# Recurrences: turned copies of X for the transpose of the inverse

**Profiler page.** The page is one execution under the profiler, slowest core; times in us unless marked ns, Lnnn a source line. Parts: engine busy times, 40 slices in busy tenths (PEclk is TensorE's granted clock), DMA queues, the critical chain, the costliest instruction groups (busy, mean ns, idle before and its releaser), DMA issues. The chain is left out here.

```text
span 3200.1 us, 36095 instructions
## 1 busy us (share of the span) xinstructions
PE 2844.3 (89%) x14309; PEld 2383.2 (74%) x14309; DVE 1561.3 (49%) x1580; ACT 1132.2 (35%) x1294; POOL 637.4 (20%) x551
## 2 busy tenths in 40 slices
PE   6997979999989986999879979998899199999993
PEld 5885758888868764888768969996678178888882
DVE  5897142222233443000023956664331489898986
ACT  5113031111122224121123523333122177878783
POOL 1000242222200004222102225555320201010102
PEclk9998999999999997999889978998898599999996
DMA  3111192212134402332131232221321399999995
GB/s 107 46 33 27 29 387 77 79 64 74 53 131 138 148 30 75 97 98 72 53 116 55 74 108 71 65 57 60 123 81 46 133 385 416 412 416 415 412 411 229
DMA packets 252240, 472.02 MB, mean 148 GB/s; under 512 B 16081, under 2 KB 178241, under 8 KB 226769
## 3 DMA queue, kind: packets, MB, share of 16 engines
q1 hardware_dynamic: 222016, 360.75, 31.8%
q0 software_dynamic: 21328, 78.48, 6.1%
q10 hardware_dynamic: 8769, 31.10, 2.4%
HBM read 378.73 MB, written 91.56 MB: 147 GB/s over the span
## 5 line engine op out<-in xcount | busy, mean ns | idle before, releaser
L3015 DVE TENSOR_TENSOR ex_w_lo<-xT,ex_w_hi 128x2048 fp32r<-128x2048 f32 x132 | 302.2, 2290 | 60.9 <-ACT ex_w_hi L2955 56.4
L102 PE MATMUL ps<-hT_hi,ff_w_hi 128*128 128x512 f32 x704 | 276.4, 393 | 14.5 <-POOL hT_lo L218 14.5
L2955 ACT ACTIVATE ex_w_hi<-xT 128x2048 fp32r<-128x2048 f32 x132 | 252.9, 1916 | 102.1 <-PE ps L104 57.8
L104 PE MATMUL ps<-hT_hi,ff_w_lo 128*128 128x512 f32 x704 | 274.9, 390 | 0.0
L103 PE MATMUL ps<-hT_lo,ff_w_hi 128*128 128x512 f32 x704 | 274.9, 390 | 0.0
L102 PE MATMUL ps<-ex_w_hi,ex_X_hi 128*128 128x512 f32 x528 | 210.8, 399 | 7.0 <-DVE ex_X_lo L3020 7.0
L104 PE MATMUL ps<-ex_w_hi,ex_X_lo 128*128 128x512 f32 x528 | 207.7, 393 | 0.0
L103 PE MATMUL ps<-ex_w_lo,ex_X_hi 128*128 128x512 f32 x528 | 207.0, 392 | 0.0
L102 PE MATMUL ps<-hT_hi,ga_w_hi 128*128 128x512 f32 x448 | 176.6, 394 | 2.8 <-POOL hT_lo L218 2.8
L103 PE MATMUL ps<-hT_lo,ga_w_hi 128*128 128x512 f32 x448 | 176.2, 393 | 0.0
L104 PE MATMUL ps<-hT_hi,ga_w_lo 128*128 128x512 f32 x448 | 175.9, 393 | 0.0
(11 more groups left out here) (463 smaller groups left out, 6787.7 us busy)
## 6 DMA issues: line engine op xcount, KB each, us to landing
xT<-in_w_up_dram SPq DMA_DIRECT2D x66, 1024.0 KB, 9.1
ex_raw<-in_w_gate_dram SPq DMA_DIRECT2D x64, 1024.0 KB, 8.9
xT<-in_w_down_dram SPq DMA_DIRECT2D x64, 1024.0 KB, 9.5
scr_y<-ff_zero POOLq DMA_DIRECT2D x1, 24576.0 KB, 76.9
dn_w<-in_w_down_dram SPq DMA_DIRECT2D x44, 512.0 KB, 3.7
scr_y<-ex_yo POOLq DMA_DIRECT2D x33, 512.0 KB, 8.3
ga_w<-in_w_in_dram SPq DMA_DIRECT2D x28, 512.0 KB, 4.0
ff_w<-in_w_gate_dram SPq DMA_DIRECT2D x22, 512.0 KB, 3.9
```

The source lines that it names most:

```text
L102: pe.matmul(out, w_hi, x_hi, start=start, stop=False)
L104: return pe.matmul(out, w_lo, x_hi, start=False, stop=stop)
L2955: act.activation(w.hi[:, n % PART, :], raw[n % RAW], ACT.Copy).then_inc(rounded, 1)
L3015: dve.tensor_tensor(w.lo[:, n % PART, :], raw[n % RAW], w.hi[:, n % PART, :], ALU.subtract).then_inc(split, 1)
```

**Starting point.**

| | us |
|---|---|
| median of 3 runs | 3206.33 (3206.12 to 3207.98) |
| profiled execution, its own time | 3201.76 |
| its span | 3200.1 |
| PE busy | 2844.3 (89%) |
| DVE busy | 1561.3 (49%) |
| ACT busy | 1132.2 (35%) |
| POOL busy | 637.4 (20%) |

**Computes.**

```python
def gdn_chunk(S, inp):
    ...
    ratio = jnp.exp(jnp.where(incl, G[..., :, None] - G[..., None, :], -jnp.inf))
    L = jnp.where(strict, beta[..., :, None] * ratio * jnp.einsum('bhtk,bhsk->bhts', k, k), 0.0)
    rhs = jnp.concatenate([beta[..., None] * v, (beta * jnp.exp(G))[..., None] * k], axis=-1)
    sol = lax.linalg.triangular_solve(jnp.eye(C, dtype=L.dtype) + L, rhs,
                                      left_side=True, lower=True, unit_diagonal=True)
    u0, w = sol[..., :GD_DV], sol[..., GD_DV:]
    u = u0 - jnp.einsum('bhtk,bhkv->bhtv', w, S)
    attn = jnp.einsum('bhtk,bhsk->bhts', q, k) * ratio
    o = jnp.exp(G)[..., None] * jnp.einsum('bhtk,bhkv->bhtv', q, S) + jnp.einsum('bhts,bhsv->bhtv', attn, u)
    G_end = G[..., -1:]
    S_new = jnp.exp(G_end)[..., None] * S + jnp.einsum('bhsk,bhsv->bhkv', k * jnp.exp(G_end - G)[..., None], u)
    return S_new, o.transpose(0, 2, 1, 3)
```

**Modification.** Y is no longer built level by level. After the product of level n+1, TensorE turns X of level n into bank 7, and ScalarE copies the whole bank into Y. Only the last level (7, or 4 for chunk 0) still has a product for Y and a subtraction on VectorE. The product for X now waits for ScalarE's copy. Instructions keep their place except those shown; the turned copies stand at fixed places in ScalarE's order.

```diff
@@ scalar @@
+                def turned(c, lev):
+                    wait(act, "ty", c, lev - 1)
+                    wait(act, "y", c, 1)
+                    act.activation(Y2[:, c % 2], bank(7), ACT.Copy).then_inc(ev["yt"], 1)
...
                     exp_level(c, 4)
                     out_of("tkda", t, kda[:], 4, "kda")
+                    turned(c, 2)
                     if more:
                         exp_g(n)
                     exp_level(c, 5)
                     out_of("u", t, us[:], 3, "us")
+                    turned(c, 3)
                     exp_level(c, 6)
                     if more:
                         exp_ratio(n)
+                    turned(c, 4)
                     exp_b(c)
                     if t:
                         out_of("og", t, oT[:, HEADS:, before], 2, "og_out")
                     exp_level(c, 7)
+                    turned(c, 5)
                     if more:
                         exp_to_end(c)
                         exp_level(n, 1)
                     rectangle(c, 6)
+                    turned(c, 6)
                     if t:
                         out_of("oa", t, oT[:, 0:HEADS, before], 3, "oa_out")
@@ vector @@
-                def update_y(c, lev):
-                    wait(dve, "dy", c, lev - 1)
-                    wait(dve, "y", c, lev - 1)
-                    right = sides(Y2[:, c % 2], lev)[1]
-                    dve.tensor_tensor(right, right, packed(K.ps[:, 7, 0:N4], lev), ALU.subtract).then_inc(ev["y"], 1)
+                def update_y(c):
+
+                    wait(dve, "dy", c)
+                    wait(dve, "yt", c)
+                    right = sides(Y2[:, c % 2], tops(c))[1]
+                    dve.tensor_tensor(right, right, packed(K.ps[:, 7, 0:N4], tops(c)), ALU.subtract).then_inc(ev["y"], 1)
...
                     update_x(c, 2)
                     mask(c, 2)
-                    update_y(c, 2)
...
-                    update_y(c, 7)
+                    update_y(c)
                     state_a(t)
@@ tensor @@
                 def spread_x(c, lev):
                     wait(pe, "pm", c, lev - 1)
-                    wait(pe, "y", c, lev - 1)
+                    if lev == 2:
+                        wait(pe, "y", c, 1)
+                    else:
+                        wait(pe, "yt", c, lev - 2)
                     if lev < tops(c):
                         half_columns(6, lev, Y2[:, c % 2], Pm[:, lev - 2], 0).then_inc(ev["dx"], 1)
 
-                def spread_y(c, lev):
+                def turn_x(c, lev):
+                    wait(pe, "x", c, lev)
+                    turn(7, X2[:, c % 2]).then_inc(ev["ty"], 1)
+
+                def spread_y(c):
+                    lev = tops(c)
                     half_columns(7, lev, Pm[:, lev - 2], Y2[:, c % 2], 1).then_inc(ev["dy"], 1)
...
                     spread_x(c, 2)
-                    spread_y(c, 2)
 
                     product(c, 3)
+                    turn_x(c, 2)
                     a_level(c, 3)
                     solved(t)
                     spread_x(c, 3)
-                    spread_y(c, 3)
 
                     product(c, 4)
+                    turn_x(c, 3)
...
                     product(c, 7)
+                    turn_x(c, 6)
                     a_level(c, 7)
                     if more:
                         turn_m(n)
                         a_level(n, 0)
                     state_a(t)
                     spread_x(c, 7)
-                    spread_y(c, 7)
+                    spread_y(c)
                     if more:
                         a_level(n, 1)
```

More of the change, by code:

```diff
@@ L1541, in stage_recurrences @@
         in_f=(48, 64), in_v=(16, 16),
-        kk=(1, 1), kq=(0, 1), tk=(1, 1), tv=(1, 1), tm=(1, 1), p=(3, 6), dx=(2, 5), dy=(3, 6), alev=(0, 8),
+        kk=(1, 1), kq=(0, 1), tk=(1, 1), tv=(1, 1), tm=(1, 1), p=(3, 6), dx=(2, 5), dy=(1, 1), ty=(2, 5), alev=(0, 8),
         r=(0, 1), u=(1, 1), og=(0, 1), dsg=(1, 1), oa=(0, 1), dsa=(1, 1), tkda=(1, 1),
-        kb=(1, 1), rt=(1, 1), rtm=(0, 1), lt=(1, 1), at=(0, 1), qe=(0, 1), y=(4, 7), x=(3, 6), pm=(3, 6), d=(0, 7),
+        kb=(1, 1), rt=(1, 1), rtm=(0, 1), lt=(1, 1), at=(0, 1), qe=(0, 1), y=(2, 2), yt=(2, 5), x=(3, 6), pm=(3, 6), d=(0, 7),
         mask=(0, 6), rs=(0, 1), sg=(1, 1), sa=(1, 1),
@@ L1843, in _ @@
                 exp_ratio(1)
+                turned(0, 2)
                 exp_level(1, 1)
+                turned(0, 3)
                 keys(1)
@@ L2013, in _ @@
                 update_x(0, 2)
-                update_y(0, 2)
                 product(0, 3)
@@ L2018, in _ @@
                 update_x(0, 3)
-                update_y(0, 3)
                 product(0, 4)
@@ L2022, in _ @@
                 masked_ratio(1)
-                update_y(0, 4)
+                update_y(0)
                 attention(1)
@@ L2048, in _ @@
                     mask(c, 3)
-                    update_y(c, 3)
                     product(c, 4)
@@ L2056, in _ @@
                     mask(c, 4)
-                    update_y(c, 4)
                     product(c, 5)
@@ L2067, in _ @@
                     mask(c, 5)
-                    update_y(c, 5)
                     product(c, 6)
@@ L2078, in _ @@
                         exponents(n, 2)
-                    update_y(c, 6)
                     product(c, 7)
@@ L2232, in _ @@
                 pe.wait_ge(exped, 3)
-                spread_y(0, 2)
                 product(0, 3)
+                turn_x(0, 2)
                 k_by_k(1)
                 spread_x(0, 3)
-                spread_y(0, 3)
                 product(0, 4)
+                turn_x(0, 3)
                 k_by_q(1)
                 spread_x(0, 4)
-                spread_y(0, 4)
+                spread_y(0)
                 turn_k(1)
@@ L2270, in _ @@
                     spread_x(c, 4)
-                    spread_y(c, 4)
                     product(c, 5)
+                    turn_x(c, 4)
                     a_level(c, 5)
@@ L2278, in _ @@
                     spread_x(c, 5)
-                    spread_y(c, 5)
                     product(c, 6)
+                    turn_x(c, 5)
                     a_level(c, 6)
@@ L2288, in _ @@
                     spread_x(c, 6)
-                    spread_y(c, 6)
                     product(c, 7)
+                    turn_x(c, 6)
                     a_level(c, 7)
```

**Outcome.** Run time stayed within half a per cent, up by 0.18%.

The changed kernel takes 3212.95 us (median of 22 runs, 3203.35 to 3221.95). The kernel before, run beside it, takes 3208.24 us (22 runs, 3196.86 to 3214.38). The ratio is 1.0018, with a 95% interval of 1.0010 to 1.0027: slower, by about 5.8 us (the means of the runs differ by 5.85 us, the medians by 4.71). The profiled execution took 3209.85 us (span 3208.1) against 3201.76.

What follows compares the result with a forecast made beforehand. TensorE was taken to bound the recurrences (busy 258.9 of 270 us). Four levels at +0.34 us, one at -0.11 and +0.5 for ScalarE's queue gave +1.75 us a chunk, times 8 +14 us: 3220 us, range 3211 to 3230.

Steps and rivals of the forecast that it cites:

- The main cause: Between X product and next level's product: removing the Y product's 0.89 us brings only 0.11 us, the rest becomes a wait.
- The turn is paid in full: Behind the next level's product, at four levels a chunk: a turn occupies TensorE about 0.45 us, net +0.34 us each.
- The turn at level 6 costs nothing: At level 6 the turn falls into TensorE's 1.63 us wait for Sg, so that level comes out at -0.11 us.
- ScalarE's in-order queue: At level 7 ScalarE's work behind the last turned copy delays TensorE; with 0.1 us at the k by q product, +0.5.
- Eight chunks at full clock: Over the eight full chunks: the sum of +1.75 us a chunk was multiplied by 8, giving +14 us.
- The rival: X's update comes early enough for no wait: 0.44 us per level kept, about 3190 us; chance of faster 0.07.

**Why the prediction was right in its direction and too large in its size.**

**The main cause.** The change takes five Y products (the products that built the inverse's transpose) out of each chunk and adds five turns of X and five copies on ScalarE. The prediction said that the Y product only filled a time in which TensorE had to wait for VectorE's updated X anyway, so that taking it away leaves a wait. That is what happened. Behind the X products of levels 3 to 6 the distance to the next level's product fell only from 1.79 to 1.62 us, though 0.89 us of work had gone, and TensorE now waits 0.65 us there. In a chunk at full clock (34.67 us before) the kernel with neither the Y products nor the turns and copies, which leaves the inverse wrong, took 34.07 us: the removal brought 0.60 us for 4.46 us of work. The changed kernel took 36.07, so the turns and copies cost 2.00 us, and the sum is +1.40. With four extra transposes laid into each empty place, a chunk took 36.08 us, no more than without them. With two of ScalarE's copies moved back it took 35.80, and with the product of the first recurrence's level laid into four of the five empty places besides, 33.80 us, and the kernel 3195.06 us against 3207.9 before. The same product moved in the kernel before, where the Y product still fills the place, brought nothing (3219.61 us against 3207.3). So the change is slower because the place of the removed product stays empty, while four of the five turns stand where TensorE had no slack.

**The turn is paid in full: mis-sized.** The prediction had +0.34 us for each of four levels: 0.45 for the turn less 0.11 for the earlier product. The product came 0.17 us earlier: its load starts 0.05 us behind the end of VectorE's update (2047.81 to 2047.86) and not the 0.11 us that the prediction took from another pair of instructions. The turn put what follows back by only 0.39 us: four transposes take 0.44 us, but their first load starts 0.84 us behind a product's and not 0.89, in the kernel before too (2058.20 to 2059.04). Three of the levels came out at +0.22 us each (2.68 to 2.90 us from the X product to the KQ product), and at level 2, where VectorE masks before it updates X, the product came only 0.07 us earlier and the level out at +0.32.

**The turn at level 6 costs nothing: right.** The prediction said that this turn, of level 5's X, falls into TensorE's wait for the state Sg. That wait shrank from 1.63 to 1.33 us, and from the X product of level 5 to the output behind the wait it takes 5.20 us after 5.28 (2052.05 to 2057.25, 2047.58 to 2052.86): -0.08 us, against a forecast of -0.11.

**ScalarE's in-order queue costs 0.5 us in a chunk: right in size, not in its parts nor in worth.** The prediction had 0.1 us ahead of the product of k and q (the q product) and 0.4 at level 7, since other copies stand behind the turned ones in ScalarE's order. The q product starts 0.24 us later and the next chunk's level 1 product 0.29 us later, 0.53 together, so the nearness of the sum is in part luck. But with two copies moved back so that both stalls vanished, a chunk fell only from 36.07 to 35.80 us: 0.22 us went into the wait for Sg.

The sum of these parts is 0.32 + 3 x 0.22 - 0.08 + 0.53 = 1.43 us, and a chunk at full clock took 1.40 us longer (34.67 to 36.07). The forecast was 1.75.

**Eight chunks at full clock: the step that failed.** The prediction multiplied one chunk by eight, 14 us, and 8 x 1.40 would be 11.2. The ratio says 5.8 us. The sum took for granted that TensorE's clock would be the same on both sides. It was not, in the profiles: the kernel before spent 36.30 us in two of its chunks at a mean clock of 0.95, and the changed kernel none of its chunks 2 to 7. That is 3.3 us given back in the pair of profiles; chunk 1 (38.19 and 35.29 us, clocks 0.73 and 0.85) went the same way, 2.90 us shorter where +1.40 was due. Against that stand chunk 0 (17.77 and 20.55 us, clocks 0.81 and 0.58) and the stretch from the last chunk's first X to its last output product (40.46 and 44.93 us, clocks 1.00 and 0.92; up to the last product of Sg, both at full clock, 32.29 and 34.00). All of the recurrences took 307.73 and 316.89 us, +9.16, and the stages around them differ by 2 to 4 us in this pair without having been changed.

The runs say more than one pair of profiles. The mean granted clock of a whole execution was 0.9415 in the 22 runs of the changed kernel and 0.9398 in 30 later runs of the kernel before. In the 22, a run with 0.001 more clock was 2.6 us shorter, in the 30 it was 1.7 us (slope of a straight line through the runs), so 0.0017 is worth some 3 to 4.5 us; this is an estimate, as the slope shows that the two go together and not which causes which. In the kernel without Y products, turns and copies the mean clock was lower (0.9360, 10 runs), and there the gain of 4.8 us from eight chunks did not appear. So most of the distance from 11.2 to 5.8 us goes along with the clock, but no run held the clock fixed: the cause stays argued.

**The time and the chances.** 3212.95 us lies inside the range of 3211 to 3230 but near its lower end, and luck had a part in it: the kernel before measured 3208.24 us on these runs and not the 3206.33 that the forecast started from. The forecast of 3220 us stood for +14 us, 2.4 times the 5.8 measured. The chance of 0.80 for slower by over 0.2% was too sure: the ratio of 1.0018 lies just within 0.2%, which had 0.13, and its interval reaches over that bound.

**The rival,** that the update of X might come early enough for the next product to follow without a wait, fell: TensorE waited for it before 39 products between 1925 and 2200 us. Busy time did not show it. The Trainium skill ("Perfetto Trace Analysis", section "Identifying the Most-Contended Engine") advises to judge TensorE's headroom not by matmul busy time but by the matmul FLOPs done and by the share of time that its weight loads are busy. Here both shares fell, weight loads from 257.96 to 232.99 us of 270 and matmuls from 258.93 to 240.83, while a chunk at full clock became 1.40 us longer: the headroom grew and was spent waiting.

**What to carry to other kernels.**

Before work is taken off the engine that bounds a stage, look at what the next instruction of that engine waits for. Work that stands between a product and the step that needs its result back from another engine fills a wait, and its removal brings only what it was longer than that wait. Here the way from the X product over VectorE's update to the next product took 1.62 us, 4.46 us of work taken out of a chunk brought 0.60 us, and independent work moved into four of the five empty places brought 2.00. A wait removed upstream may also come back at the next one that is fixed by another engine, as it did here at the wait for Sg.

**What the runs showed of the hardware.**

TensorE's clock fell behind short waits. In the kernel before with the swapped order, a wait of 2.36 us stood in each chunk from the second on, and between 0 and 1.5 us behind its end the loads took 0.55 instead of 0.30 us for two. The granted clock was 0.50 from 2062.6 to 2066.0 us, which is the level of 1.2 GHz and not that of 2.4, at a loss of some 1.65 us in the chunk. In the kernel before, the same happened in two of six chunks behind a wait of about 1.6 us; with the wait at 1.90 us (product of the decayed level in the empty place) in one of six, at 1.78 us (no Y products, turns and copies) in two of six, and at 1.33 us in none of the changed kernel's but in two of six of the kernel with extra transposes. The kernel without turns had one fall more, in the middle of a chunk, where the loads of Rs and Y took 1.77 us for eight, and the last wait, which ended 1.8 us before them, was one of 0.74 us for the update of X.

Equal waits came out both ways. Ahead of the last chunk's product of Rs and Y, TensorE waited 1.89 us in the kernel before and in the changed one; the eight loads behind it took 0.97 us in the first and 1.78 us in the second:

```profile
2200.63 0.97 PEld L2099 LDWEIGHTS ps<-rc_Rs,rc_Y 128*128 128x128 f32 x8 [1.89 <-issue]
```

```profile
2209.46 1.78 PEld L2105 LDWEIGHTS ps<-rc_Rs,rc_Y 128*128 128x128 f32 x8 [1.89 <-issue]
```

So the length of the last wait alone does not decide. The Trainium skill ("TensorE: Matmul & The Clock Gate", section "HAM oscillation — how this bites in real kernels") tells of a matmul kernel in which TensorE waits for a DMA between stretches of matmuls and starts each stretch at the lower clock. The trace agrees, with a wait for VectorE in the place of the DMA, for the kernel with the wait of 2.36 us, where every chunk from the second on ran at 0.91 to 0.95, and shows it now and then for the shorter waits.
